# Sixteen gate tiles moved between the near keys and the near values of a hybrid decoder block

## The chip, the cores and the metric

The kernel runs on the 8 cores of one Trainium2 chip. Every core runs the same program on its own 128 output tokens; the cores don't talk to each other. The metric is the device time of the slowest core, in microseconds (us). PE is TensorE, ACT ScalarE, DVE VectorE, POOL GpSimd; SP's queue issues the loads of the weights.

## What is computed

One decoder block on x of 1024 tokens by 1024 features, float32, with two branches side by side, then a SwiGLU layer and a last RMSNorm:

```
proj = rmsnorm(x) @ w_in        # aq ak av gq gk gv gr glr ga gb
attn = dilated_attention(rope(aq), rope(ak), av)   # 3 groups of 4 heads, head size 128
       # group 0: window 128, dilation 1 (near);  1: 512, 4;  2: 2048, 16; merged by softmax sums
log_a = log_sigmoid(glr @ w_gate_lr + b_gate) / 16 # per head and feature
gla  = rmsnorm(gla_chunked(gq, gk, gv, log_a)) * silu(gr)   # S_t = diag(a_t) S_{t-1} + k_t^T v_t; o_t = q_t S_t
x    = x + (sigmoid(ga) * (attn @ w_branch_a) + sigmoid(gb) * (gla @ w_branch_b)) @ w_out
x    = x + (silu(g) * u) @ w_ffn_down           # g, u = split(rmsnorm(x) @ w_ffn_in)
out  = rmsnorm(x)
```

## The kernel before

**Who computes what.** A core owns every fourth token of one half of the sequence (128 tokens) and sees a window of 1024 positions that ends with them. `ht` is that window's x by feature, `h3` every fourth token of it. Groups 1 and 2 use `h3`; near attention (group 0) uses the last 640 positions of `ht` (`NEAR`), and the gated linear branch all 1024.

**Tiles of weights.** All weights (and x itself, later, by token) come as tiles ("units") of 128 x 1024 float32, 512 KB each. SP loads a tile into `raw`, ACT rounds it to `whi` (L1033), DVE forms `wlo = raw - whi` over `raw` (L1390), and PE multiplies three times: hi by lo, hi by hi, lo by hi. Activations are split the same way, so a "gate tile" costs PE six matmuls of 512 columns (L606 to L608 for values, L583 to L585 for the core's own tokens, L629 for keys).

**One plan, four queues.** `unit_plan` writes the order of the tiles and `slot_plan` gives each one a buffer (slot): the one that came free first. SP waits on `multiplied`, which counts the tiles that PE is done with. ACT and DVE have the order written out by hand: `round_until(n)` and `split_until(n)` stand between their other work and bring the tiles forward to n. Each engine does what it has in program order; waits are on counting semaphores. In PE's program small jobs are put between the steps of a large product (`after`, `before`: step number to job).

**The order before**, with PE's place: keys k1, queries, values, k2, ..., q0; near keys k0 (4 tiles, 8 steps, from 96.1 us, each step waiting for `ht_ready`), then the spread of 1/rms to rows (`spread_rstd`), the low-rank product `glr` (L775), near values v0 (4 tiles, 8 steps, with the logits of the first decay gate and the near scores between the steps), linear keys gk0 to gk3 (one head and one tile each), each followed by `decayed_scores` of a head, then the gates gr0, gr1, ga0, ga1 (4 tiles each, L583 to L585), then for each of 8 feature blocks c the product of the scores with x (`scores_times_x`, L911) and of that with the values' weights (`times_values`, L924), with two tiles of gb0, gb1 between them for c = 1 to 4, then the branch, output and feed-forward weights.

**Slots.** Before x, six slots of 8 KB per partition turn round (plus four borrowed ones at the very start); from x on twelve, later fourteen, in memory that ht and the scores' inputs leave.

**On ACT and DVE in this part.** ACT: `square_row` (sums for 1/rms), `round_all` (ht_hi; POOL makes ht_lo, L466), `soft_gate(h)` (|z|, relu, exp, ln with table loads, L1191 to L1201), `decays_of_keys`, `decays_of_queries`, `round_scores`. DVE: `rotate_keys` (L1424 to L1436), into which `scale_low_rank` and `split_low_rank` (L1508, L1515) are set, `mask_scores`, `log_decays(h)` (L1577 to L1596), `decay_keys(h)`, `decay_queries(h)` (L1606 to L1628), `keep_causal(h)`, `split_scores(h)` (L1637 to L1648). The wait of PE before the x products is for `at_ready`, which `split_scores(3)` ends.

## Time and profile before

| | |
|---|---|
| median of 3 runs | 478.6 us (477.7 to 479.04) |
| the profiled execution | 476.5 us, of which its slowest core's span is 474.5 us (cores 465.2 to 474.5) |
| busy in the span | PE 440.4 us (93%), PE's weight loads 369.9, DVE 336.7 (71%), ACT 310.4 (65%), POOL 55.3 |
| chain that ended last | PE 65%, DVE 22%, DMA 8%, ACT 3% |
| moved by DMA | 103.99 MB, mean 219 GB/s |

All times are of the slowest core in one profiled execution and count from its first instruction. "Idle before" is an engine's gap ahead of an instruction, with what ended it. Busy times of PE overlap from one matmul to the next, so the time from one start to the next counts, not the mean of one. In the tables by stretches the busy times stand in the order PE, PE's weight loads, DVE, ACT, POOL; the clock is the granted one as a share of full speed, and the DMA share is the mean over 16 DMA engines.

### The profile page before, as it was taken

The page shows a single profiled execution, that of the slowest core. Times are in us where ns is not written, and L with a number is a line of the kernel's source. Part 1 is how long each engine was busy: PE and PEld are TensorE (multiplying, and loading weights), DVE is VectorE, ACT ScalarE, POOL GpSimd, SP SyncE. Part 2 cuts the span into 40 slices and gives each one's busy share as a digit, 9 for nine tenths or more (in the row PEclk, how much of TensorE's full clock was granted, in tenths as well). Part 3 has the DMA queues.
Part 4 walks back from the last instruction along what each step waited for, and adds up shares of the span by engine and source line. Part 5 has one row for each costly group of instructions (what it writes and reads, how often), then busy time and mean ns, then how long its engine had stood idle before and what let it go on. Part 6 is the DMA issues. An engine that isn't in the chain of part 4 may idle for free.

```text
span 474.5 us, 5789 instructions; the slowest of 8 cores (465.2 to 474.5 us)
## 1 busy us (share of the span) xinstructions
PE 440.4 (93%) x2216; PEld 369.9 (78%) x2216; DVE 336.7 (71%) x424; ACT 310.4 (65%) x429; POOL 55.3 (12%) x80
## 2 busy tenths in 40 slices
PE   2969999799999999999995998999999899999994
PEld 2948997689977779888873887888867678888882
DVE  2558668970169285677679765755599999989874
ACT  4564768868721946647947754745667788778773
POOL 1100003504600004141232200000000000000000
PEclk9979999999999999988988899999999999999998
DMA  7999939847511211011055679997899999999961
GB/s 211 284 335 334 318 138 320 287 158 241 183 51 50 80 54 50 13 62 46 3 142 221 222 229 303 340 349 278 260 294 316 334 295 337 342 339 311 325 267 44
DMA packets 29403, 103.99 MB, mean 219 GB/s; under 512 B 3616, under 2 KB 3744, under 8 KB 29376
## 3 DMA queue, kind: packets, MB, share of 16 engines
q1 hardware_dynamic: 27504, 97.66, 62.9%
q10 hardware_dynamic: 1152, 4.19, 2.7%
q0 software_dynamic: 720, 1.77, 1.2%
q8 instruction: 17, 0.28, 0.3%
q14 instruction: 10, 0.08, 0.1%
HBM read 103.09 MB, written 0.52 MB: 218 GB/s over the span
## 4 chain that ended last, share of the span: by engine, by line
PE 65%; DVE 22%; DMA 8%; ACT 3%; SPq 2%; issue 1%; DVEq 0%; ACTq 0%
PE ps L629 18%; DVE wlo L1390 11%; PE ps L583 7%; PE ps L585 6%; PE ps L584 6%; PE ps L911 6%; DMA raw<-wstream 4%; DMA x_sub<-xtok 4%; PE ps L924 2%; PE ps L608 2%; PE ps L607 2%; PE ps L606 2%; PE ps L1000 2%; PE ps L640 2%; PE ps L1002 2%; PE ps L1001 2%
## 5 line engine op out<-in xcount | busy, mean ns | idle before, releaser
L1390 DVE TENSOR_TENSOR wlo<-raw,whi 128x1024 fp32r<-128x1024 f32 x170 | 205.7, 1254 | 46.4 <-ACT whi L1033 45.8
L1033 ACT ACTIVATE whi<-raw 128x1024 fp32r<-128x1024 f32 x170 | 170.1, 1054 | 32.7 <-DMA raw<-wstream 31.9
L583 PE MATMUL ps<-wlo,h_hi 128*128 128x512 f32 x168 | 69.9, 416 | 13.5 <-DVE wlo L1390 13.5
L584 PE MATMUL ps<-whi,h_hi 128*128 128x512 f32 x168 | 68.0, 405 | 0.0
L585 PE MATMUL ps<-whi,h_lo 128*128 128x512 f32 x168 | 67.9, 404 | 0.0
L583 PEld LDWEIGHTS ps<-wlo,h_hi 128*128 128x128 f32 x168 | 33.2, 198 | 23.7 <-DVE wlo L1390 16.7
L585 PEld LDWEIGHTS ps<-whi,h_lo 128*128 128x128 f32 x168 | 33.0, 197 | 7.4
L584 PEld LDWEIGHTS ps<-whi,h_hi 128*128 128x128 f32 x168 | 33.3, 198 | 6.4
L629 PE MATMUL ps<-ht_lo,whi 128*128 128x512 f32 (+3 forms) x128 | 37.4, 374 | 0.0
L629 PE MATMUL ps<-ht_hi,whi 128*128 128x512 f32 (+3 forms) x128 | 36.0, 363 | 0.0
L629 PE MATMUL ps<-ht_hi,wlo 128*128 128x512 f32 (+3 forms) x128 | 36.0, 363 | 0.0
L466 POOL TENSOR_TENSOR ht_lo<-xt_raw,ht_hi 128x1024 fp32r<-128x1024 f32 x8 | 20.8, 2598 | 81.1 <-ACT ht_hi L1071 81.1
L629 PEld LDWEIGHTS ps<-ht_hi,whi 128*128 128x128 f32 x128 | 23.4, 193 | 3.6
L629 PEld LDWEIGHTS ps<-ht_hi,wlo 128*128 128x128 f32 x128 | 23.4, 193 | 3.5
L629 PEld LDWEIGHTS ps<-ht_lo,whi 128*128 128x128 f32 x128 | 23.3, 197 | 2.9
L911 PE MATMUL ps<-at_hi,wlo 128*128 128x512 f32 (+1 forms) x64 | 22.8, 356 | 0.0
L911 PE MATMUL ps<-at_hi,whi 128*128 128x512 f32 (+1 forms) x64 | 22.8, 355 | 0.0
L911 PE MATMUL ps<-at_lo,whi 128*128 128x512 f32 (+1 forms) x64 | 22.4, 350 | 0.0
L1000 PE MATMUL ps<-wlo,hid_hi 128*128 128x512 f32 x44 | 18.2, 413 | 0.7 <-DVE hid_lo L1780 0.7
L1298 ACT ACTIVATE ah_hi<-ps,vecs 128x512 fp32r<-128x512 f32 x8 | 5.5, 685 | 20.3 <-PE ps L911 20.3
L1002 PE MATMUL ps<-whi,hid_lo 128*128 128x512 f32 x44 | 17.2, 392 | 0.0
L1001 PE MATMUL ps<-whi,hid_hi 128*128 128x512 f32 x44 | 17.2, 391 | 0.0
(267 smaller groups left out, 831.3 us busy)
## 6 DMA issues: line engine op xcount, KB each, us to landing
raw<-wstream SPq DMA_DIRECT2D x162, 512.0 KB, 7.3
xt_raw<-xt SPq DMA_DIRECT2D x8, 512.0 KB, 9.8
x_all<-xtok ACTq DMA_DIRECT2D x8, 512.0 KB, 4.9
raw<-xblk SPq DMA_DIRECT2D x8, 512.0 KB, 9.2
x_raw<-x3t SPq DMA_DIRECT2D x4, 256.0 KB, 8.0
x_sub<-xtok SPq DMA_DIRECT2D x2, 512.0 KB, 16.3
x<-xtok SPq DMA_DIRECT2D x1, 512.0 KB, 12.4
gain_sb<-gain SPq DMA_DIRECT2D x1, 512.0 KB, 13.9
```

The source lines that it names most:

```text
L466: pool.tensor_tensor(ht_lo[:, c, :], xt_raw[:, c, :], ht_hi[:, c, :].bitcast(F32), ALU.subtract)\
L583: pe.matmul(dst, x_hi[:, k, :], w_lo[:, kk, :], start=first, stop=False)
L584: pe.matmul(dst, x_hi[:, k, :], w_hi[:, kk, :], start=False, stop=False)
L585: mm = pe.matmul(dst, x_lo[:, k, :], w_hi[:, kk, :], start=False, stop=last)
L606: pe.matmul(bank(b), x_hi(k, t), w_lo[:, kk, :], start=(k == 0), stop=False)
L629: mm = pe.matmul(flat[:, at:at + m], a[:, kk, cols], x(k, at - h * width, m), start=at // HALF not in opened, stop=(k == KC - 1 and a is w ...
L911: mm = pe.matmul(dst[:, :, q:P], a[:, t, :], s[:, t, :, q:P], start=(t == 0 and s is at_lo), stop=(t == KC - 1 and a is x_lo), skip_group_ ...
L1000: pe.matmul(bank(4 + half), x_hi, w_lo[:, kk, :], start=first, stop=False)
L1001: pe.matmul(bank(4 + half), x_hi, w_hi[:, kk, :], start=False, stop=False)
L1002: mm = pe.matmul(bank(4 + half), x_lo, w_hi[:, kk, :], start=False, stop=last)
L1033: act.activation(whi[SLOT[u]][:, :], raw[SLOT[u]][:, :], ACT.Copy).then_inc(rounded, 1)
L1390: dve.tensor_tensor(wlo[s][:, :], raw[s][:, :], whi[s][:, :].bitcast(F32), ALU.subtract)\
```

## The change

- The plan of tiles. gr0 (4 tiles) goes into k0 (after its steps 5 and 7), gr1 after the low-rank product, ga0 and ga1 between the steps of v0. gb0 and gb1 come right after gk3, ahead of x, no longer between the values products.
- All sixteen are multiplied into bank 0, one half after the other, and copied raw by ACT, scaled by 1/rms (`own_copy`), to `silu_r` and `sig_a`, which lie where slot 5 was. Silu and sigmoid are applied later, each on a whole row.
- From k0 on five slots turn round instead of six. Three more are free after gk3 (`KEYS_SLOTS`), six more at x.
- Near attention is banded. Query block b of 32 queries (of four) sees only keys 128b to 128b + 255 of the 640: scores, mask and exponentials are 256 wide for each head, 8 turns take the place of 20, and the output sums two key tiles for each block.
- `decayed_scores` is cut into four parts, put between steps 4 to 7 of the next key tile (head 3: between gb tiles).
- The orders on ACT, DVE and POOL follow. The logits of heads 1 to 3 come one place earlier. ACT writes the decays of the queries to `mid_exp` and `beg_exp`, buffers of their own.

```diff
+GATE_SLOT = 5
+KEYS_SLOTS = (6, 7, 8)
+RESIDUE_SLOTS = (9, 10)
+DECAY_SLOTS = (11, 12, 13, 14)
...
-    for name in ("k1", "gq", "v1", "q1", "k2", "q2", "v2", "q0", "k0", "v0"):
+    for name in ("k1", "gq", "v1", "q1", "k2", "q2", "v2", "q0"):
         add(name, 4)
+    plan.extend((("k0", 0), ("k0", 1), ("k0", 2), ("gr0", 0), ("gr0", 1), ("k0", 3), ("gr0", 2), ("gr0", 3)))
+    add("gr1", 4)
+    for j in range(4):
+        plan.append(("v0", j))
+        plan.extend((f"ga{j // 2}", 2 * (j % 2) + i) for i in range(2))
     for h in range(HEADS):
         add(f"gk{h}", 1)
-    for name in ("gr0", "gr1", "ga0", "ga1"):
+    for name in ("gb0", "gb1"):
         add(name, 4)
...
+        if n == START_K0:
+            del free[GATE_SLOT]
+        if n == FIRST["gb0"]:
+            free.update({s: LAST["gk3"] for s in KEYS_SLOTS})
+        if n == FIRST["x"]:
+            free.update({s: LAST["gb1"] for s in (*RESIDUE_SLOTS, *DECAY_SLOTS)})
...
+            def near_scores():
+                for h in range(HEADS):
+                    for blk in range(4):
+                        mm = pe.matmul(ps[blk * BLOCK:(blk + 1) * BLOCK, 1 + h // 2, h % 2 * BAND:(h % 2 + 1) * BAND],
+                                       q_t[0][:, h * P + blk * BLOCK:h * P + (blk + 1) * BLOCK],
+                                       k0[:, h, blk * P:blk * P + BAND], start=True, stop=True)
...
-                   {3: lambda: gate_logits(0), 5: lambda: near_scores(0), 7: lambda: near_scores(2)})
+                   {2: first_logits, 3: near_scores, 4: lambda: own("ga0", 0, (2, 3)), 5: second_logits,
+                    6: second_branch_gates, 7: turn_near_probs})
+            own("ga1", 0, (2, 3))
...
+                for h in range(HEADS):
+                    for t in range(2):
+                        for blk in range(4):
+                            mm = pe.matmul(ps[blk * BLOCK:(blk + 1) * BLOCK, 0, h * HD:(h + 1) * HD],
+                                           pt0[:, (2 * h + t) * P + blk * BLOCK:(2 * h + t) * P + (blk + 1) * BLOCK],
+                                           v0[:, blk + t, h * HD:(h + 1) * HD], start=(t == 0), stop=(t == 1))
...
+            gla_keys(0, {2: near_output, 3: third_logits})
+            gla_keys(1, {1: turn_attention, **decayed(0, 4)})
+            gla_keys(2, {1: lambda: gate_logits(3), **decayed(1, 4)})
+            gla_keys(3, decayed(2, 4))
             pe.wait_ge(z_read, HEADS)
+            own("gb0", 0, (0, 1, 2))
+            for part, (name, j) in enumerate((("gb0", 3), ("gb1", 0), ("gb1", 1), ("gb1", 2))):
+                own(name, int(name[2]), (j,))
+                decayed_part(3, part)
+            own("gb1", 1, (3,))
...
 # ACT
-            round_until(LAST["k0"] + 2)
+            round_until(START_K0 + 4)
             square_row(0)
             for t in range(1, 5):
                 square_row(t)
                 round_all(3 + t)
...
+                round_until(START_K0 + 4 + t)
...
+            round_until(LAST["gr1"] + 1)
+            own_copy("gr", 0, output_row)
             round_gate(0)
+            round_until(FIRST["ga0"])
...
+            round_until(FIRST["v0"] + 5)
             act.wait_ge(k_ready, 3)
             soft_gate(0)
+            round_gate(1)
+            round_until(FIRST["v0"] + 6)
+            exps(0, 3, p0)
...
+            round_until(FIRST["v0"] + 9)
+            soft_gate(1)
+            round_gate(2)
+            round_until(FIRST["v0"] + 12)
...
+            round_until(FIRST["gb1"] + 2)
             round_scores(3)
+            round_until(LAST["gb1"] + 2)
+            act.activation(output_row, output_row, ACT.Silu).then_inc(gates_ready, 1)
+            act.activation(sig_a[:, :], sig_a[:, :], ACT.Sigmoid).then_inc(gates_ready, 1)
...
 # DVE
-            ahead("k0")
+            split_until(START_K0 + 9)
             def scale_low_rank():
                 dve.wait_ge(glr_done, 1)
...
                 split_gate(0)
+                split_until(LAST["gr1"])
             def split_low_rank():
...
+                split_until(FIRST["ga0"])
...
+            split_until(FIRST["v0"] + 5)
+            mask_scores(0, 3, banks(1, 2).rearrange("p (h n) -> p h n", h=HEADS), p0, mask0[:, :], 3 * HEADS)
...
+            split_gate(1)
             log_decays(0)
+            split_until(FIRST["v0"] + 8)
             combine_shares()
             combine_residue()
...
             decay_queries(0)
+            split_until(FIRST["v0"] + 9)
             split_gate(2)
             log_decays(1)
+            split_until(FIRST["gk0"] + 2)
+            combine_near()
...
+            split_until(FIRST["gk1"] + 5)
             keep_causal(1)
+            log_decays(3)
             decay_keys(2)
             decay_queries(2)
+            split_scores(1)
+            split_until(FIRST["gk2"] + 5)
             keep_causal(2)
             decay_keys(3)
             decay_queries(3)
+            split_scores(2)
+            split_until(FIRST["gb1"] + 2)
             keep_causal(3)
             split_scores(3)
```

## Rows read from the trace of the kernel before

**Rows 1.** Table by stretches: stretch, length, busy (count) by engine, clock, DMA, GB/s.
```profile
132.00:190.00 58.00, 57.48 (x281) 47.24 (x279) 39.53 (x52) 29.43 (x40) 5.94 (x14) 1.00 0.17 56
235.90:288.50 52.60, 44.46 (x209) 36.42 (x208) 38.38 (x54) 33.84 (x52) 10.13 (x13) 0.90 0.66 204
```

**Rows 2.** PE's waits, 95 to 290 us: total, times, longest.
```profile
PE ps L583 <- DVE wlo L1390: 6.2, 2, 5.7
PE ps L924 <- DVE ah_lo L1695: 2.0, 1, 2.0
```

**Rows 3.** Chain that ended last: start, us, what (last row after 290).
```profile
101.43 3.85 PE ps L629 x24
...
158.05 2.16 PE ps L802 x8
...
185.77 4.46 PE ps L856 x40
...
193.42 5.45 PE ps L629 x24
...
202.08 0.89 PE ps L829 x8
...
206.25 4.21 PE ps L629 x12
...
299.02 4.57 PE ps L911 x24
```

**Rows 4.** PE's instructions in order of time, 201 to 206 us.
```profile
203.04 0.29 PE L835 MATMUL ps<-q_beg,k_end 128*64 128x16 f32 x2
```

**Rows 5.** DMA issues, 132 to 200 us: count, KB each, median us to landing.
```profile
raw<-wstream SPq DMA_DIRECT2D x5, 512.0 KB, 3.3
```

**Rows 6.** ACT in order of time, a row's square to the next ht_hi.
```profile
118.70 1.04 ACT L1059 ACTIVATE x_all<-x_all 128x1024 f32<-128x1024 f32 x1
...
121.43 1.06 ACT L1071 ACTIVATE ht_hi<-xt_raw 128x1024 fp32r<-128x1024 f32 x1
```

**Rows 7.** POOL in order of time, ht_lo after that ht_hi.
```profile
122.57 2.41 POOL L466 TENSOR_TENSOR ht_lo<-xt_raw,ht_hi 128x1024 fp32r<-128x1024 f32 x1 [1.29 <-ACT ht_hi L1071]
```

**Rows 8.** DVE in order of time: rotation, log_decays, decays, first and last each.
```profile
135.74 2.82 DVE L1424 TENSOR_TENSOR k<-ps,rstd_b 128x2560 f32<-128x2560 f32 x1
...
149.18 1.22 DVE L1515 TENSOR_TENSOR glr_t<-glr_full,glr_t 64x1024 fp32r<-64x1024 f32 x1
...
199.35 1.23 DVE L1577 SCALAR_TENSOR_TENSOR log_a<-log_a,soft 128x1024 f32<-128x1024 f32 x1 [3.02 <-ACT soft L1199]
...
203.85 1.22 DVE L1596 TENSOR_TENSOR soft<-b_cum 128x1024 f32<-128x1024 f32 x1
...
252.69 1.21 DVE L1606 TENSOR_TENSOR k_end<-ps,k_end 128x1024 f32<-128x1024 f32 x1
...
256.59 0.28 DVE L1628 TENSOR_TENSOR q_l<-q_beg,vecs 128x32 f32<-128x32 f32 x2
```

**Rows 9.** ACT in order of time: soft_gate(0), first and last.
```profile
153.33 1.12 ACT L1191 ACTIVATE soft<-ps,vecs 128x1024 f32<-128x1024 f32 x1 [6.56 <-DVE k L1436]
...
161.60 0.20 ACT L1201 ACTIVATE stats<-stats 128x1 f32<-128x1 f32 x1
```

**Rows 10.** ACT and DVE, the last head's scores: first and last.
```profile
271.80 1.14 ACT L1226 ACTIVATE at_hi<-ps,stats 128x128 fp32r<-128x128 f32 x4 [0.85 <-PE ps L842]
...
274.22 1.14 DVE L1648 SCALAR_TENSOR_TENSOR at_lo<-at_own,stats,at_hi 128x128 fp32r<-128x128 f32 x4
```

**Rows 11.** The table by stretches around PE's waits; columns as in rows 1.
```profile
25.00:30.00 5.00, 1.45 (x7) 0.87 (x6) 2.05 (x4) 3.45 (x5) 0.00 (x0) 0.82 1.00 335
30.00:35.00 5.00, 5.00 (x12) 3.94 (x13) 3.59 (x4) 3.17 (x3) 0.00 (x0) 0.50 1.00 330
85.00:90.00 5.00, 2.76 (x16) 1.96 (x15) 5.00 (x3) 4.47 (x7) 2.88 (x1) 1.00 0.79 235
258.00:264.00 6.00, 5.94 (x15) 4.67 (x16) 4.72 (x5) 2.58 (x3) 2.15 (x1) 0.53 0.30 84
```

More of the change, by code:

```diff
@@ L43 @@
 NEAR_T = NEAR // P
+BAND = 2 * P
+BLOCK = P // 4
 ROPE = HD // 4
@@ L429, in _ @@
                     sp.dma_start(xt_raw[:, k, :], xt[k]).then_inc(xt_loaded[k], 16)
-                if n == LAST["ga0"]:
+                if n == LAST["gb1"]:
                     sp.wait_ge(multiplied, LAST["gk3"] + 1)
@@ L586, in token_unit, with own @@
                 mm.then_inc(multiplied, 1)
-            def own(name, b):
-                for j in range(4):
+            def own(name, b, parts=range(4)):
+                for j in parts:
                     token_unit(name, j, bank(b), h3_hi[:, :, P:SUB], h3_lo[:, :, P:SUB])
@@ L753, in second_output, with first_output_gates @@
                 residue_output(2, 0)
+            def first_output_gates():
+                pe.wait_ge(o_copied, 2)
+                own("gr0", 0, (0, 1))
             def spread_rstd():
@@ L758, in spread_rstd @@
                 spread_rows(diag[:, :, :].rearrange("p t n -> p (t n)"), 1, S, rows_done)
+                own("gr0", 0, (2, 3))
             pe.wait_ge(v_ready, 4)
@@ L778, in _ @@
             mm.then_inc(glr_done, 1)
+            pe.wait_ge(own_copied, 1)
+            own("gr1", 0)
             def gate_logits(h):
@@ L846, in turn_near_probs @@
-            def turn_near_probs():
-                pe.wait_ge(probs_ready, 3 * HEADS)
+                if part == 0:
+                    pe.wait_ge(gla_scaled, h + 1)
+                    pe.wait_ge(keys_scaled, h + 1)
+                    pe.wait_ge(levels_scaled, h + 1)
+                    if h == 0:
+                        pe.wait_ge(z_read, 3)
+                    else:
+                        pe.wait_ge(at_ready, 2 * h - 1)
+                        pe.wait_ge(own_kept, h)
+                    for t in range(4):
+                        pe.matmul(ps[:, 6, t * P:(t + 1) * P], k_end[m][:, t * P:(t + 1) * P], q_l0[:, :],
+                                  start=True, stop=True)
+                elif part < 3:
+                    for t in (2 * part - 2, 2 * part - 1):
+                        pe.matmul(ps[:, 7, t * P + 32 * t:t * P + 32 * t + 32], k_mid[m][:, t * P:(t + 1) * P],
+                                  q_mid[:, 32 * t:32 * t + 32], start=True, stop=True)
+                        q = 32 * t + OWN_CH
+                        pe.matmul(ps[0:CH, 7, t * P + q:t * P + q + OWN_CH],
+                                  k_end[m][:, HALF + t * P:HALF + t * P + CH], q_beg[:, q:q + OWN_CH],
+                                  start=True, stop=True)
+                else:
+                    for blk in range(2):
+                        at = 2 * blk * P + 64 * blk + 32
+                        pe.matmul(ps[:, 7, at:at + 32], k_l2[:, blk, :], q_l2[:, blk, :], start=True, stop=True)
+                    for t in range(2):
+                        mm = pe.matmul(ps[:, 7, t * P + 64:(t + 1) * P], k_l1[:, t * P:(t + 1) * P], q_l1[:, :],
+                                       start=True, stop=True)
+                    mm.then_inc(at_done, 1)
@@ L1666, in _ @@
                               attn_hi[:, :, :].bitcast(F32), ALU.subtract).then_inc(attn_split, 1)
-            decay_keys(1)
-            split_until(FIRST["gk1"] + GLA_AHEAD)
+            split_until(FIRST["gk0"] + 5)
             dve.wait_ge(gla_mask_loaded, 16)
             keep_causal(0)
+            decay_keys(1)
             decay_queries(1)
             split_scores(0)
-            split_gate(3)
-            log_decays(2)
+            split_until(FIRST["gk1"] + 5)
             keep_causal(1)
-            split_scores(1)
+            log_decays(3)
             decay_keys(2)
             decay_queries(2)
-            split_until(FIRST["gk2"] + GLA_AHEAD)
+            split_scores(1)
+            split_until(FIRST["gk2"] + 5)
             keep_causal(2)
-            log_decays(3)
-            split_until(FIRST["gr1"] + 2)
-            split_scores(2)
             decay_keys(3)
             decay_queries(3)
-            ahead("gr0")
-            ahead("gr1")
-            split_until(LAST["ga1"])
+            split_scores(2)
+            split_until(FIRST["gb1"] + 2)
             keep_causal(3)
```

310 lines of the change are left out of this document (127 added, 183 removed).

## The prediction

> **What bounds the kernel now.** I read the page's slices first: PE is busy in nearly every one, so the question is where it isn't and where it is slow. The table by stretches [rows 1] shows two different middles. In 132 to 190 us (keys k0 just done, values v0) PE has work for 57.5 of 58 us while the DMA engines are 17% busy. In 235.9 to 288.5 us (mostly the gate tiles gr0, gr1, ga0, ga1) PE works 44.5 of 52.6 us, at a mean granted clock of 0.90. The wait list [rows 2] names the gaps: 6.2 us for wlo of a weight tile, and 2.0 us for ah_lo ahead of the first values product. So PE bounds the stretch up to gk3's end, and the arrival of tiles (DMA, ACT's whi, DVE's wlo, in that order) bounds the gate stretch. The end of the kernel, from wa0 on, keeps its instructions and I leave its time alone.
>
> The reader should fix one number: what lies between the end of the fourth key tile gk3 (235.9) and the first values product (288.5), 52.6 us. A matmul of 512 columns costs 0.227 us (24 in 5.45, [rows 3]), a gate tile of six 1.37. The work in the stretch is 16 x 1.37 = 21.9, two sets of decayed scores at 4.1 (202.1 to 206.2, [rows 3]), and the two products x0 and x1 at 4.6 each: 39.3. Lost are 13.3 us, by waits and by the half clock after them. Two more sets of decayed scores, at 202 and 219 us, are followed by slow matmuls: 12 in 4.21 us [rows 3] for 2.73, so 1.5 lost each. Recoverable in all: 16.3 us.
>
> **PE's own work.** The gate products are the same ones, moved. Near scores go from 4 heads x 640 columns (2.16 for two heads, 4.3 in all, [rows 3]) to 16 products of 32 queries x 256 keys. The bound from above is by columns: 4096 against 2560, 6.9 us. From below it is what the smallest matmuls take: each product leaves two records, and L856's 40 of 128 columns come at 0.11 each; L835's pair, with 64 weight columns and 16 moving ones, is no cheaper (0.29, [rows 4]). The 32 records then need 3.5. I take 6.9, since at 256 columns they are nearer to L802's. The near output goes from 20 products (40 records, 4.46, [rows 3]) to 32 (64 records): 64 x 0.11 = 7.1; half of it, 3.6, is the lower bound should neighbours overlap. I take 7.1. Twenty turns at 0.11 become eight: -1.3. Sum: +2.6 +2.6 -1.3 = +3.9.
>
> The 32-query blocks write partitions 0, 32, 64 and 96. The rows show no narrow matmul cheaper than 0.11. The Trainium skill ("TensorE: Matmul & The Clock Gate", Part 3: Packing small matmuls) says that small matmuls whose outputs start at such partitions sit in different column groups and run at the same time; an estimate by that page is 1.7 for the scores and 1.8 for the output. No row of before shows it.
>
> **What the new order costs.** ACT and DVE work in program order, so a tile that is rounded late holds back everything written behind it. I laid the new order out from the start of k0 (96.1, unchanged), with durations from rows: 3.3 us from issue to landing [rows 5], 1.0 for whi, 1.15 for wlo. "v0 part 2" is the third tile of v0. Durations are rounded to 0.1.
>
> 1. *Last step of k0.* With slot 5 gone, tile gr0 part 3 may load only when k0 part 2 is multiplied, at 123.1 (as before; nothing new precedes it). It lands at 126.8 with SP's issue. ACT rounds it ahead of square_row(4) and round_all(7), which take 3.8 [rows 6] and so end at 131.6; POOL's ht_lo takes 2.4 [rows 7]: 134.0. PE is there at 123.1 + 2.7 (gr0 parts 0, 1) + 3.85 (a step of k0, [rows 3]) = 129.6. Wait 4.4. The squares 5 to 7 and the root follow, the diagonal is ready at 139.1, PE at 138.0: 1.1.
> 2. *gr1 and v0 part 0.* The spread ends 140.9. ACT copies rstd_b and rounds gr1 part 1; DVE can start k0's rotation at 144.1. From its first product to glr_t's end it took 135.7 to 150.4 [rows 8], 14.7 us; now two splits are inside it (2.3), and the splits of gr1 part 2 and of v0 part 0 stand behind glr_full and behind glr_t: 155.8 and 162.1. PE, with gr0 parts 2, 3 and the low-rank product (32 x 0.227), wants them at 153.6 and 158.5. Waits 2.2 and 3.6.
> 3. *v0 part 2.* v0 part 0 is done 6.8 later, 168.9. ACT rounds ga0 part 3, freed by it (173.6), then runs soft_gate(0), 8.4 with its table loads [rows 9]; z is read at 175.8 (PE 0.3 early). DVE masks the near scores, splits gate 1, runs log_decays(0), 5.6 [rows 8], and only then splits v0 part 2: 192.0. PE is there at 188.9. Wait 3.1.
> 4. *ga1 part 2.* The same loop with soft_gate(1) and log_decays(1): 8.5 + 0.3 + 0.6 + 5.6 + 1.15 from 196.4 give 212.7; PE, after v0 parts 2 and 3, two gate tiles, logits and turns, comes at 209.7. Wait 3.0.
> 5. *Decayed scores in parts.* They come after step 4 of the key tile, 6.8 us after the previous set. For head 2, DVE stands behind keep_causal (0.7), log_decays(3) (5.6, now ahead of the keys), decay of keys and queries (4.2, [rows 8]) and half of split_scores (1.1): 11.6. Wait 4.8. For heads 0 and 1 the chain is short enough.
> 6. *gb0, gb1.* The four tiles of gb1 load only when gk3 is multiplied. The first is split behind split_scores(2): 1.4 after PE wants it, and 0.4 is lost on the scores' low half. gb1 part 3 is rounded behind round_scores(3) and split behind split_scores(3): at_done, 3.5 as in 271.8 to 275.3 [rows 10], and 1.15. Nothing covers it: 4.8. (Before, four ga1 tiles of PE work did.)
> 7. *First values product.* ACT has two new table loads with silu and sigmoid on whole rows, then four roundings, before ah_hi(0): 2.0, as now.
>
> Sum of the waits: 5.5 + 5.8 + 3.4 + 3.0 + 4.8 + 6.6 + 2.0 = 31.1. Where the work on ACT and DVE grows (eight copies of 0.6), it lies in these chains or beside PE. The eight gb tiles taken out between the values products save there the 10.9 they cost here. The weight stream behind is ahead in both.
>
> Clock: a wait of 3.6 us before 30 and the one of 5.66 us before 258 are followed by clock 0.50 and 0.53, one of about 2.2 in all between 85 and 90 leaves 1.00 [rows 11]. The half clock from 258 to 264 cost 2.9. Four of the new waits are 3.6 or longer; behind two of them a DVE or ACT chain absorbs part (1.7 and 0.9 left), so 0 to 8.4, or 14 if the waits of 3.0 and 3.1 count too. I take 4.
>
> **The sum.** -16.3 + 3.9 + 31.1 + 4 = +22.7 on the profiled execution's 476.5 us (span 474.5 and 2.0 around it): 499.2. The median shown is 2.1 above that execution: 501.3.
>
> **Rivals.**
> - *Blocks side by side.* Scores 1.7, output 1.8. Only part shows: the scores lie in the loop of point 3, where v0 part 2 then waits 6.3 for DVE at 189.8 instead of 3.1. 6 us less: 495. For it: four different partition ranges in a row. Against: the 0.11 floor [rows 3, 4].
> - *The waits overlap.* Tiles land earlier or chains run faster, and half the waits go: +18.7 - 15.5, so about 482. For it: nine of twelve waits are under 4.4 us and rest on sums of many short steps.
> - *The other side: the tiles are ready.* If DVE's splits of points 2 to 4 are never late, PE runs through as it does in 101 to 240 now, and the gate stretch's loss goes: 478.6 - 16.3 + 3.9 and the waits of points 5 to 7 cut to their uncovered core (3.6 after at_done, 2): 472; with everything hidden, 466. It decides where the added waits and clock stay under 12.4 us. For it: DVE is busy 39.5 of 58 us there [rows 1], so it has the time on average. Against: the order, not the load, makes them late.
> - *Nothing changes:* waits and gains cancel, 478 to 480.
>
> **How the numbers follow.** Forecast (waits as computed, narrow matmuls serial) 0.55, 490 to 512; side by side 0.17, 486 to 506; half the waits 0.10, 481 to 489; cancel 0.03; faster 0.15, 464 to 477. The likeliest gives 501. The top end is +18.7 + 14 = 511.3 on the median; the low end, 479, takes in the case of half the waits and leaves out 0.15 below and a little above. Measurement tells about 0.3% (1.4 us) from no change: slower 0.82, same 0.03, faster 0.15.
>
> **What will show it.** In the wait list of after: PE waits for wlo at gr1 part 2, v0 parts 0 and 2, ga1 part 2 and gb1 part 3 (the longest), a wait for POOL's ht_lo in k0's last step, one for at_lo or q_l in gk3. Fewer or shorter ones make me wrong. Scores and outputs show their price in PE's own rows: 64 output records in 7 us or in under 2. The gap from gk3's end to the first values product should be about 34 us; from the start of k0 to gk3's end about 189 where it was 139.8.

## The result: 4.8% slower, as forecast, with two errors in the forecast that cancel

The changed kernel takes 500.64 us (median of 4 runs, 499.85 to 503.17) where the kernel before takes 478.15 beside it: ratio 1.0479, 95% interval 1.0443 to 1.0515. The forecast was 501.0. The total was right by luck: two of its terms were wrong by 8.3 and 9.3 us, in opposite directions, and the rest of this text is mostly about them. The profiled executions are further apart than the medians (503.17 less 476.5 is 26.7, the medians' difference 22.5), and the forecast was of 22.7.

In some executions two or more cores ran at 0.92 of the clock or less and ended late: below, the executions that this lengthened clearly are left out of medians and ratios and those cores out of figures by core, and the whole time says little for "gr0 part 3 rounded later" (two such cores in every execution) and "scores in one part" (in two of three).

Of the changed kernel's page, the span and, by slices, PE's load and clock:

```profile
span 501.2 us, 5852 instructions; the slowest of 8 cores (490.1 to 501.2 us)
...
PE   2979999899797795979998786999999999999994
...
PEclk9979999999889897999999598999999999999999
```

The weak slices have moved: from one block after gk3 to six places from 130 us to 320 us. The table by stretches, first from k0's first product to gk3's last, then to the first values product, then to the end; after it four short stretches, each beginning with or just behind a wait of PE (columns as in [rows 1], which hold the same middle stretch of before):

```profile
97.30:290.40 193.10, 167.22 (x868) 138.57 (x869) 107.35 (x159) 108.21 (x161) 40.88 (x58) 0.93 0.33 98
290.40:324.50 34.10, 27.85 (x137) 23.10 (x136) 22.17 (x39) 21.82 (x35) 4.19 (x4) 0.90 0.90 265
324.50:501.20 176.70, 165.92 (x802) 135.71 (x802) 140.34 (x154) 119.35 (x157) 0.00 (x0) 1.00 0.86 277
...
165.00:170.00 5.00, 4.38 (x13) 3.49 (x14) 5.00 (x4) 1.50 (x2) 0.00 (x0) 0.66 0.20 67
195.00:200.00 5.00, 4.98 (x13) 3.92 (x14) 4.82 (x9) 1.91 (x4) 3.38 (x7) 0.54 0.06 15
279.00:284.00 5.00, 5.00 (x18) 4.35 (x18) 1.83 (x4) 0.00 (x0) 0.00 (x0) 0.50 0.00 0
312.00:317.00 5.00, 5.00 (x15) 4.00 (x16) 1.95 (x2) 4.94 (x6) 2.28 (x1) 0.64 0.97 329
```

The first and the last of these stretches in the kernel before:

```profile
96.10:235.90 139.80, 138.77 (x722) 118.08 (x721) 83.56 (x137) 87.59 (x134) 30.14 (x49) 0.98 0.24 81
...
288.50:474.50 186.00, 176.11 (x850) 145.05 (x850) 149.24 (x162) 127.10 (x167) 0.00 (x0) 0.99 0.89 296
```

The first stretch has 193.1 us where it had 139.8 (forecast 189), the second 34.1 where it had 52.6 (forecast 34), the last 176.7 where it had 186.0. With a start 1.2 later that is the whole difference of the spans, 501.2 less 474.5. The DMA share is 0.33 in the first stretch where it was 0.24, and 0.90 in the second. PE's waits name other engines. The head of the wait list from 95 to 325 us (total, times, longest, as in [rows 2]):

```profile
PE ps L590 <- DVE wlo L1423: 9.5, 4, 4.7
PE ps L614 <- DVE wlo L1423: 9.1, 2, 5.8
PE ps L865 <- DVE at_lo L1679: 5.5, 2, 4.9
...
```

Where they are, in PE's instructions by time (start, duration; in brackets the wait ahead):

```profile
125.74 0.50 PE L590 MATMUL ps<-wlo,h_hi 128*128 128x512 f32 x1 [1.22 <-ACT o L1194]
...
135.72 0.90 PE L637 MATMUL ps<-ht_lo,whi 128*128 128x512 f32 x2 [3.14 <-POOL ht_lo L471]
...
159.25 0.50 PE L590 MATMUL ps<-wlo,h_hi 128*128 128x512 f32 x1 [2.35 <-DVE wlo L1423]
...
165.62 0.79 PE L614 MATMUL ps<-wlo,ht_hi 128*128 128x512 f32 x1 [3.31 <-DVE wlo L1423]
...
180.92 1.93 PE L811 MATMUL ps<-k,q_t 128*32 128x256 f32 x32
...
195.02 0.79 PE L614 MATMUL ps<-wlo,ht_hi 128*128 128x512 f32 x1 [5.81 <-DVE wlo L1423]
...
216.67 0.50 PE L590 MATMUL ps<-wlo,h_hi 128*128 128x512 f32 x1 [1.56 <-DVE wlo L1423]
...
225.60 1.96 PE L895 MATMUL ps<-v,pt 128*32 128x128 f32 x64 [1.81 <-ACT sig_a L1205]
...
278.91 2.04 PE L865 MATMUL ps<-q_l,k_end 128*128 128x128 f32 x8 [4.87 <-DVE at_lo L1679]
...
311.74 0.79 PE L590 MATMUL ps<-wlo,h_hi 128*128 128x512 f32 x1 [4.69 <-DVE wlo L1423]
```

Three things are to be seen. First, the waits stand where they were forecast, most at the forecast size. Second, the 32 score products and the 64 output records take 1.93 and 1.96 us, not 6.9 and 7.1. Third, the first record behind a long wait tells the clock: 0.50 behind waits of 2.35 and 1.56, 0.79 behind those of 3.31, 5.81 and 4.69, where the stretches above show 0.54 to 0.66; the eight records behind 4.87 take 2.04 where 1.13 is usual (0.50 in 279 to 284).

### The profile page after: what moved, and what is told of

The parts are those of the page before. It is cut to its first block, busy times and chain, and to the rows that moved or that the text cites. A ratio compares the mean times of both kernels' runs of the same rounds, so it can differ in the third digit from the quotient of the medians.

```text
span 501.2 us, 5852 instructions; the slowest of 8 cores (490.1 to 501.2 us)
## 1 busy us (share of the span) xinstructions
PE 442.0 (88%) x2244; PEld 367.7 (73%) x2244; DVE 334.4 (67%) x423; ACT 311.0 (62%) x431; POOL 59.9 (12%) x80
## 4 chain that ended last, share of the span: by engine, by line
PE 49%; DVE 20%; DMA 10%; ACT 8%; issue 6%; POOL 4%; SPq 1%; ACTq 0%; DVEq 0%; POOLq 0%
PE ps L637 12%; DVE wlo L1423 9%; PE ps L947 7%; DMA raw<-wstream 7%; PE ps L590 4%; PE ps L592 4%; PE ps L591 4%; DMA x_sub<-xtok 4%; PE ps L960 2%; PE ps L614 2%; PE ps L616 2%; PE ps L615 2%; PE ps L1031 1%; DVE b_cum L1617 1%; PE ps L1033 1%
## 5 line engine op out<-in xcount | busy, mean ns | idle before, releaser
L1064 ACT ACTIVATE whi<-raw 128x1024 fp32r<-128x1024 f32 x170 | 171.9, 1055 | 56.1 <-DMA raw<-wstream 55.8
L591 PE MATMUL ps<-whi,h_hi 128*128 128x512 f32 x168 | 66.9, 398 | 0.0
L637 PE MATMUL ps<-ht_lo,whi 128*128 128x512 f32 (+3 forms) x128 | 39.1, 388 | 3.6 <-POOL ht_lo L471 3.1
L614 PE MATMUL ps<-wlo,ht_hi 128*128 128x512 f32 x40 | 17.8, 445 | 9.1 <-DVE wlo L1423 9.1
L947 PE MATMUL ps<-at_lo,whi 128*128 128x512 f32 (+1 forms) x64 | 22.7, 355 | 0.0
L1673 DVE COPY_PREDICATED at_own<-gla_mask,ps 128x512 f32<-128x512 int32 x4 | 3.0, 746 | 27.1 <-PE ps L880 27.1
```

The costliest lines, as they stand in the source:

```text
L591: pe.matmul(dst, x_hi[:, k, :], w_hi[:, kk, :], start=False, stop=False)
L614: pe.matmul(bank(b), x_hi(k, t), w_lo[:, kk, :], start=(k == 0), stop=False)
L637: mm = pe.matmul(flat[:, at:at + m], a[:, kk, cols], x(k, at - h * width, m), start=at // HALF not in opened, stop=(k == KC - 1 and a is w ...
L947: mm = pe.matmul(dst[:, :, q:P], a[:, t, :], s[:, t, :, q:P], start=(t == 0 and s is at_lo), stop=(t == KC - 1 and a is x_lo), skip_group_ ...
L1064: act.activation(whi[SLOT[u]][:, :], raw[SLOT[u]][:, :], ACT.Copy).then_inc(rounded, 1)
```

## The experiments

The start of k0 shifts by some us from core to core and run to run, so beside the ratio I give PE's time from k0's first product to the first values product in the profiled execution: on the slowest core, and as the median of the cores. The last column is the median of the cores' spans over all executions of a kernel.

| kernel | median, us | ratio to before (95%) | k0 to values: slowest core | median of cores | median core span |
|---|---|---|---|---|---|
| before | 478.15 | 1 | 192.4 | 190.4 | 471.6 |
| changed | 500.64 | 1.0479 (1.0443 to 1.0515) | 227.2 | 225.3 | 496.0 |
| blocks one after another | 504.89 | 1.0591 (1.0557 to 1.0625) | 229.9 | 229.2 | 500.2 |
| scores in one part | 498.09 | 1.0424 (1.0354 to 1.0494) | 223.2 | 219.3 | 489.8 |
| log_decays(3) later | 504.46 | 1.0577 (1.0541 to 1.0613) | 230.1 | 227.7 | 498.4 |
| v0 part 2 split early | 503.58 | 1.0551 (1.0504 to 1.0599) | 229.4 | 226.3 | 497.9 |
| gr0 part 3 rounded later | 504.26 | 1.0584 (1.0553 to 1.0615) | 228.3 | 225.9 | 494.2 |
| gr1, v0 part 0 early | 493.05 | 1.0337 (1.0284 to 1.0391) | 219.7 | 217.6 | 486.8 |
| gb1 part 3 early | 498.87 | 1.0458 (1.0399 to 1.0517) | 227.4 | 223.5 | 492.8 |
| log_decays(3) later, POOL too | 498.12 | 1.0455 (1.0297 to 1.0613) | 223.6 | 224.0 | 492.6 |
| all orders mended | 491.05 | 1.0285 (1.0249 to 1.0321) | 217.5 | 214.8 | 485.6 |
| waits filled | 506.66 | 1.0613 (1.0545 to 1.0681) | 233.8 | 230.8 | 501.7 |
| waits filled, mended | 495.36 | 1.0416 (1.0370 to 1.0462) | 219.7 | 219.7 | 490.4 |
| before, near part banded | 471.06 | 0.9874 (0.9831 to 0.9917) | 186.3 | 184.5 | 465.9 |

### Do the 32-query blocks run side by side?

```diff
-                for h in range(HEADS):
-                    for blk in range(4):
+                for blk in range(4):
+                    for h in range(HEADS):
```
(and the same for the output: `blk` outermost)

> The changed kernel with the loops of the banded near products turned round: all products of one 32-query block before the next block, so that neighbours write the same partitions. Same products, same result. Theory A (neighbours on different partitions run at the same time): the 32 records of the near scores go from 1.9 us to about 6.8, the 64 of the near output from 2.0 to about 7. The scores' 4.9 us come out of PE's wait of 5.8 us before v0 part 2 and mostly don't show; the output's 5 us do: about +4 to +6 us on the changed kernel. Theory B (narrow products are simply cheap): both keep their times and the kernel its.

PE's rows of this kernel:

```profile
181.94 4.59 PE L811 MATMUL ps<-k,q_t 128*32 128x256 f32 x32 [0.42 <-ACT log_a L1237]
...
196.05 0.50 PE L614 MATMUL ps<-wlo,ht_hi 128*128 128x512 f32 x1 [3.17 <-DVE wlo L1423]
...
226.61 5.96 PE L895 MATMUL ps<-v,pt 128*32 128x128 f32 x64 [0.24 <-ACT sig_a L1205]
```

The same products in another order cost 5.96 for 1.96, and 4.59 for 1.93: 6.7 us of PE work. So in the changed kernel's order neighbours do overlap, which is theory A. (The score products add to nothing, so sums into the same place, one right behind the other, are not what slows them.) The wait at v0 part 2 fell from 5.81 to 3.17 at the same time, and the near output's from 1.81 to 0.24; what is left is 4.3 us in the medians. Note 3.17: it is what the forecast computed for serial blocks (3.1), and 5.81 is near what it computed for blocks side by side (6.3). Part of that agreement is chance, as the forecast had the serial scores at 6.9 us and they took 4.59.

### The decayed scores in one part

```diff
-                return {first_k + part: lambda part=part: decayed_part(h, part) for part in range(4)}
+                return {KC - 1: lambda: [decayed_part(h, part) for part in range(4)]}
```

> The changed kernel with the four parts of the decayed scores of heads 0 to 2 all after step 7 of the key tile, as before the change. Theory A (DVE's program order makes the wait): head 2's scores are asked for 10.9 us after the previous set instead of 6.8, DVE's chain of 11.6 us leaves a wait under 2 us where 4.9 stood, and the half clock behind it goes: 6 to 9 us less. Theory B (the parts keep PE's clock up): the slow matmuls that followed each whole set in the kernel before come back, 1.5 us for each of three, and eat half of it: 2 to 4 us less.

No wait of PE is left before head 2's scores, as that set now begins three steps later. But the half clock came back elsewhere. Here are the stretches in and behind head 2's set in this kernel, and in and behind head 0's in the kernel before, where the sets stood whole too:

```profile
279.00:283.00 4.00, 4.00 (x32) 3.61 (x31) 1.83 (x4) 0.00 (x0) 0.00 (x0) 1.00 0.11 37
284.00:287.00 3.00, 3.00 (x9) 2.33 (x8) 3.00 (x5) 3.00 (x10) 0.82 (x1) 0.50 0.99 356
```
```profile
202.00:205.00 3.00, 3.00 (x26) 2.73 (x24) 2.97 (x6) 0.00 (x0) 1.89 (x3) 1.00 0.57 198
206.00:209.00 3.00, 3.00 (x9) 2.42 (x9) 0.72 (x1) 2.52 (x4) 0.31 (x2) 0.50 0.01 3
```

PE did not stand still in any of them, and the clock fell to 0.50 all the same, behind a set of narrow records (16 to 128 columns). It did so behind two of the three whole sets here and behind three of four in the kernel before (202, 219 and 236 us), at 1.7 us each. In the changed kernel, with the sets in parts between wide products, it did not (1.00 in 236 to 252 and in 258 to 268). So theory B holds: the parts keep the clock up, and by that they pay for some of the wait that they bring. From k0 to the first values product the kernel is 4.0 us shorter on the slowest core, 6.0 on the median one. The intervals of the ratios overlap (2.6 us between the medians).

### Head 3's logarithms behind head 1's split

```diff
             keep_causal(1)
-            log_decays(3)
             decay_keys(2)
             decay_queries(2)
             split_scores(1)
+            log_decays(3)
```

> The changed kernel with DVE's log_decays(3) behind the decay of keys and queries and the split of head 1's scores, instead of ahead of them; nothing else moves. Theory A (program order): head 2's scores no longer wait (4.9 us, and the clock of 0.58 in the ten us behind it, worth about 4): 6 to 9 us less. Theory B (the wait only moves on): log_decays(3), POOL's sums and ACT's decays of head 3 now end later and head 3's scores wait for them after gk3: within 2 us of the changed kernel.

Both theories missed: 504.46, and the wait grew to 7.78. Rows of POOL and PE in that kernel by time, from POOL's first sum for head 3 to PE's scores:

```profile
276.87 0.19 POOL L518 COPY stats<-b_cum 128x2 f32<-128x2 f32 x1 [20.93 <-DVE b_cum L1617]
...
278.83 0.18 POOL L522 TENSOR_TENSOR stats<-b_cum 128x1 f32<-128x1 f32 x1
...
280.10 0.61 POOL L541 TENSOR_TENSOR k_l<-k_end,stats 128x256 f32<-128x256 f32 x1
...
281.64 2.05 PE L865 MATMUL ps<-q_l,k_end 128*128 128x128 f32 x8 [7.78 <-issue]
```

POOL's program has `sum_chunks(3)` ahead of `level_keys(2)`. It stood 20.93 us for head 3's b_cum, and head 2's keys, which PE needs, had been ready since 270.0. The step had been moved on DVE's queue alone, and on POOL's the work that waits for it stood ahead of something urgent.

```diff
# GpSimd
-            sum_chunks(3)
             level_keys(2)
+            sum_chunks(3)
             level_keys(3)
```

> As the kernel that moved head 3's logarithms behind head 1's split (504.46 us, wait at head 2's scores 7.78), and GpSimd builds head 2's level keys ahead of head 3's chunk sums. Theory A (GpSimd's order was what made that one slower): the wait at head 2's scores at 278.9 falls from 4.87 in the changed kernel to under 1.5 us, the clock stays higher behind it, and the time is 495 to 498. Theory B (VectorE's work ahead of head 2's scores is too long even without the logarithms, 9.5 us against 6.8): the wait is 2.5 to 4 us and the time 499 to 500.5. Theory C (it moves to head 3): the wait at 278.9 falls but that at 297.6 (0.61 in the changed kernel) grows to 3 us or more, time 498 to 501.

With both the wait before head 2's scores is gone; 3.6 us are won on the slowest core's path and 1.3 on the median core. Theory C came closest: head 3's scores now wait 3.35 for head 2's low half, which stands in DVE's order behind head 3's keys, and these wait for the late logarithms. PE's row:

```profile
290.79 1.62 PE L865 MATMUL ps<-q_l,k_end 128*128 128x128 f32 x8 [3.35 <-DVE at_lo L1679]
```

The whole time, 498.12 with an interval of 3 points, decides nothing; the median core span is 3.4 shorter.

### v0 part 2 split ahead of gate 1 and of head 0's logarithms

```diff
             dve.wait_ge(restart_loaded, 16)
+            split_until(FIRST["v0"] + 6)
             split_gate(1)
```

> The changed kernel with v0 part 2 split on DVE ahead of gate 1's split and log_decays(0), instead of behind them. PE's wait of 5.8 us before v0 part 2 and the half clock behind it (about 2.5 us) should go. Theory A (each wait is a loss of its own): 6 to 8 us less. Theory B (the loop of soft_gate, log_decays, POOL's sums and ACT's decays sets the pace): soft_gate(1) still starts when head 0's keys are decayed, so PE waits the same time later, before ga1 part 2 (1.6 us becomes 5 to 7): at most 3 us less.

PE's row at ga1 part 0 here:

```profile
203.64 0.79 PE L590 MATMUL ps<-wlo,h_hi 128*128 128x512 f32 x1 [5.54 <-ACT sig_a L1205]
```

The wait of 5.8 went (0.55 is left), and one of 5.5 took its place: ga1 part 0 writes the bank that ACT copies ga0's result from, and that copy stands in ACT's order behind head 0's decays, which wait for the sums of the logarithms. From k0 to values it is 2.2 us slower on the slowest core. That is theory B in kind, at another place than it named.

### gr0 part 3 rounded behind the last tile of ht

```diff
-                round_until(START_K0 + 4 + t)
+                round_until(START_K0 + 4 + t - (t == 3))
```

> ScalarE rounds gr0's part 3 after the last of k0's hidden tiles instead of ahead of it; nothing else changes. In the changed kernel TensorE waits 1.22 us at 125.74 and 3.14 us at 135.72 (for ht_lo of GpSimd) in k0's last step. Theory A (the prediction's point 1: the wait is ScalarE's 2.4 us of rounding that stands ahead of the hidden tile in its order): the 3.14 us fall to under 1 us, and the kernel gains 2 to 3 us against 500.6, to 498 to 499, unless gr0 part 3, which is needed next, comes late by the same amount. Theory B (the step is bound by the landing of the hidden rows or by GpSimd's own 2.4 us split): the wait stays within 0.5 us of 3.14 and the time stays at 500 to 501.

On core 1, ACT's row and PE's:

```profile
130.50 1.06 ACT L1064 ACTIVATE whi<-raw 128x1024 fp32r<-128x1024 f32 x1 [4.08 <-DMA raw<-wstream]
...
138.07 3.78 PE L657 MATMUL ps<-diag,ones 128*128 128x512 f32 x4 [6.03 <-DVE diag L1523]
```

The wait for ht_lo is gone, so its cause was ACT's order as forecast. But the next tile's rounding, which stands ahead of the squares for 1/rms, now finds its tile not landed (4.08), and the spread waits 6.03 for the diagonal. From k0 to values the median core is 0.6 us slower, and the median core span is 1.8 us shorter. So a gain is not shown, nor a loss.

### gr1 and v0 part 0 early

```diff
# ScalarE, ahead of its wait for rows_done
+            round_until(START_K0 + 9)
# VectorE, in the keys' rotation
-                split_until(LAST["gr1"])
+                split_until(LAST["gr1"] + 1)
```

> ScalarE rounds gr1's part 1 ahead of its wait for the row sums of the norm, and VectorE splits v0's part 0 together with gr1's parts, ahead of turning the low-rank gate. In the changed kernel TensorE waits 2.35 us at 159.25 (gr1 part 2) and 3.31 us at 165.62 (v0 part 0). Theory A (the order of the two engines sets these waits, the prediction's point 2): the two together fall from 5.7 to under 2.5 us, and TensorE runs at the full clock after 165.6, a gain of 3 to 4 us, to about 497. Theory B (the five buffers set them: a tile can only land when its buffer's last reader is done, whatever the order): both waits stay within 0.7 us and the time stays at 500 to 501. Theory C (the wait moves): the two fall, but the first of the queries' or the first near scores' wait at 178 to 181 grows by 1.5 us or more, and the time is 499 to 501.

PE's row at gr1 part 2:

```profile
156.39 0.50 PE L590 MATMUL ps<-wlo,h_hi 128*128 128x512 f32 x1 [0.48 <-DVE wlo L1424]
```

The waits of 2.35 and 3.31 fell to 0.48 and to none that the list shows, and with them the half clock behind v0 part 0. It gains 7.5 us from k0 to values, 7.6 in the medians: more than the 5.2 of waiting that went. Theory A, and with more gain than it expected (about 497).

### gb1's last part ahead of head 3's scores

```diff
-            round_until(FIRST["gb1"] + 2)
+            round_until(LAST["gb1"])
```
(and the same for `split_until`)

> ScalarE rounds and VectorE splits gb1's last part (part 3) ahead of head 3's scores instead of behind them. In the changed kernel TensorE waits 0.85 us at 299.55 and 4.69 us at 311.74 (gb1 part 3), and its clock is low after it. Theory A (the tile landed in time and stands behind the scores' split in the order of the engines, the prediction's point 6): the 4.69 us fall to under 1 us; head 3's low halves come later by the rounding and the split of one part, so the wait at 299.5 grows by at most 2 us; net gain 2.5 to 4.5 us, to 496 to 498. Theory B (the tile lands late: its buffer is freed only when gb1's earlier part has been used): the wait for gb1 part 3 stays at 4 to 5 us, and the scores of head 3 or the exponentials are held up behind it, time 501 to 504.

PE's rows:

```profile
311.32 0.47 PE L947 MATMUL ps<-at_lo,whi 128*128 128x512 f32 x1 [3.31 <-issue]
...
323.12 0.36 PE L960 MATMUL ps<-wlo,ah_hi 128*128 128x256 f32 x1 [0.71 <-DVE ah_lo L1732]
```

The wait at gb1 part 3 is gone, but the first product of scores with x needs head 3's low half and x's split, which DVE makes right then: 3.31 + 0.71 of the 4.69 come back. The expectation had not named that neighbour. The medians are 1.8 us apart, and the ratios' intervals overlap.

### All orders mended together

The edits to gr1 and v0 part 0 and to gb1 above, log_decays(3) with POOL's order, v0 part 2 early, and for that

```diff
+            own_copy("ga", 0, sig_a)
             decays_of_keys(0)
             decays_of_queries(0)
-            own_copy("ga", 0, sig_a)
```

> The changed kernel with every order that can be mended: gr1 part 1 rounded and v0 part 0 split early, v0 part 2 split ahead of the split of gate 1 and of head 0's logarithms with ScalarE copying ga0's result ahead of head 0's decays, head 3's logarithms behind head 1's split with GpSimd's level keys of head 2 ahead of its chunk sums, gb1 part 3 rounded and split ahead of head 3's scores. Theory A (the new time is waits by program order, each of which can be taken away): the waits at gr1 part 2, v0 part 0, v0 part 2 and head 2's scores, 16.3 us in the changed kernel's profile, fall to under 5 us and the half clock after them with it: 500.6 less 14 to 17, 484 to 487; still slower than before, since k0's last step, the near output and the output products keep theirs. Theory B (a wait only moves, as it did when v0 part 2's split alone was put ahead): new waits of 4 us or more show at ga0 part 2, gate 1's logits or the near output, and the time is 491 to 496, that of the first mended order alone.

491.05, at the lower end of theory B's times: 9.7 us less from k0 to values, of which the early gr1 and v0 part 0 alone had brought 7.5. PE's rows:

```profile
196.41 0.80 PE L614 MATMUL ps<-wlo,ht_hi 128*128 128x512 f32 x1 [4.33 <-DVE wlo L1424]
...
209.60 0.50 PE L590 MATMUL ps<-wlo,h_hi 128*128 128x512 f32 x1 [2.80 <-DVE wlo L1424]
...
284.03 2.04 PE L865 MATMUL ps<-q_l,k_end 128*128 128x128 f32 x8 [3.35 <-DVE at_lo L1680]
```

The wait before v0 part 2 is 0.53 now, and it has walked on, to v0 part 3 and ga1 part 2. The orders tried here don't mend this place, and the likely reason is that ACT and DVE have a soft gate, logarithms and decays of two heads to bring forward while tiles arrive one by one in five buffers.

### The clock by itself: the waits filled

In each long wait PE multiplies ahead of its real wait, from resident data: 64 rows of the identity by a block of zeros of it, adding zero to a bank that is being summed, or writing one that is overwritten next.

```diff
+            def fill(b, count, start=False):
+                for _ in range(count):
+                    pe.matmul(bank(b), ident[0:64, :], ident[0:64, 64:128].rearrange("p (a n) -> p a n", a=1).to_broadcast([64, 8, 64]),
+                              start=start, stop=start, skip_group_check=True)
```

> The changed kernel with its waits kept, but TensorE does not stand still in them: ahead of k0's last step (3), gr1 part 2 (2), v0 part 0 (3), v0 part 2 (6), head 2's scores (5) and gb1 part 3 (4) it multiplies the identity by zeros, 512 columns of f32 each, by the row of the norm's spread 0.945 us each; they add zero or write what is overwritten, so the result is the same. They last 21.7 us where the waits last 25.2 in the changed kernel's profile. Theory A (half clock comes from TensorE's standing still, and cost 13 us between 97 and 324 us, not the 4 taken): the stretches behind v0 part 0, v0 part 2, head 2's scores and gb1 part 3 show a granted clock of 1.00, and the time falls by 7 to 11 us to 490 to 494. Theory B (the half clock has another cause than idle time, such as load on the chip): the clock in 280 to 290 us stays near 0.6 and the time stays at 500 to 502. Theory C (fillers that begin late push real work): every tile is reached later by up to 0.9 us, 502 to 505.

Slower, 506.66, and its rows say why:

```profile
191.06 0.50 PE L628 MATMUL ps<-wlo,ht_hi 128*128 128x512 f32 x1 [0.48 <-DVE wlo L1443]
...
212.69 0.80 PE L599 MATMUL ps<-wlo,h_hi 128*128 128x512 f32 x1 [3.65 <-DVE wlo L1443]
...
275.39 8.90 PE L580 MATMUL ps<-ident 64*128 64x512 f32 x10 [4.67 <-DVE at_lo L1699]
```

Where the fillers ran in time, the clock held: v0 part 2's first record is 0.50 at 191.06, behind twelve records of fillers in 5.41 us, where it was 0.79. But the time it won was handed back at ga1 part 2, whose tile comes 21.6 us after v0 part 2's in both kernels (212.69 less 191.06, and 216.67 less 195.02): that stretch is set by ACT and DVE, not by PE. And head 2's fillers wrote the scores' bank, so they had to wait for head 1's low half too (4.67) and then ran at half clock for 8.9.

```diff
+                if (name, j) == ("ga1", 2):
+                    fill(0, 3)
...
+                    if h == 2:
+                        fill(GK_BANK[3], 5)
```
(these two against the changed kernel; the other fillers as before)

> As the kernel whose waits were filled with products by zero (506.66 us), with two mendings. Head 2's five fillers now add zero to the accumulator of gk3 and wait for nothing: there they stood behind head 1's scores, since they wrote their bank, so TensorE waited 4.67 us and then ran them at half clock for 8.9. And three fillers stand ahead of ga1 part 2, whose wait had grown to 3.65 us with half clock behind it. Theory A (TensorE's standing still brings the half clock, and half clock costs time wherever no engine behind it is the limit): every stretch of 10 us from 160 to 330 us shows a granted clock of 0.95 or more; the chain of VectorE and ScalarE hands v0's gain back, so what falls is the 4.2 us lost in 280 to 290, the 2 behind gb1 part 3 and about 1 behind v0 part 0: 492 to 494.5, 1.030 to 1.035 of before. Theory B (another cause): the clock stays under 0.8 behind head 2's scores and the time is 499 to 503.

PE's rows and two of that kernel's stretches:

```profile
271.79 4.56 PE L580 MATMUL ps<-ident 64*128 64x512 f32 x10
...
276.73 1.13 PE L885 MATMUL ps<-q_l,k_end 128*128 128x128 f32 x8 [0.39 <-DVE at_lo L1699]
```
```profile
210.00:220.00 10.00, 9.14 (x27) 5.82 (x26) 6.68 (x9) 3.12 (x7) 6.50 (x10) 0.83 0.33 109
280.00:290.00 10.00, 10.00 (x52) 8.43 (x53) 4.84 (x11) 3.65 (x10) 1.81 (x3) 1.00 0.44 142
```

Ten fillers' records at 0.46 each where they took 0.89, and 1.00 in 280 to 290 where the changed kernel has 0.58. The core's mean clock is 0.988 against 0.958. To put a size on it I add PE's busy time times (1 - clock) over stretches of 1 us between k0 and the first values product: 7.9 us before, 13.3 changed, 1.7 filled. From k0 to the first values product the slowest core is 7.5 quicker (5.6 on the median core); the rest of the 11.6 turned into waits. In whole time the medians are 5.3 apart and the ratios 0.6 points (3 us), with intervals that overlap a little; 495.36 and 1.0416 are above the 494.5 and 1.035 that theory A expected at most. Theory A holds for the long waits: what PE did before the clock fell was to stand still, and with fillers in those places it no longer fell. Standing still is not the whole of it, though. The clock fell once more here, behind fillers and a wait of 0.85 us (0.83 in 210 to 220), and behind whole sets of narrow scores it falls with no wait at all (above). What brings it down there was not tried by itself.

### The banded near attention on the kernel before

The sixteen narrow score products, 32 output products and eight turns, and every tile where it was.

> The kernel before, with the banded near attention alone: sixteen score products of 32 queries by 256 keys, thirty-two output products, eight turns; every weight tile stays where it was. Theory A (that part is a gain by itself: the stretch 132 to 190 us of the kernel before is bound by TensorE, and the blocks run side by side as in the changed kernel, scores 1.9 for 4.3 us, output 2.0 for 4.5, turns 1.3 less): 6 us less, 471 to 473 where the kernel before takes 478. Theory B (freed time is given back: the next weight tiles or the arrival of the gate tiles after gk3, which was the limit there, don't come earlier, because their loads wait for buffers that free with TensorE's pace): 475 to 478, and the wait of 5.7 us in 246 to 258 grows. Theory C (blocks serial): 478 to 482.

PE's rows:

```profile
182.75 1.95 PE L853 MATMUL ps<-v,pt 128*32 128x128 f32 x64
...
250.93 0.79 PE L585 MATMUL ps<-wlo,h_hi 128*128 128x512 f32 x1 [5.88 <-DVE wlo L1386]
```

471.06, 1.3% faster than before (ratio 0.9874): theory A, and the version that beats both kernels. The gate stretch's wait is 5.88 where it was 5.66, so almost nothing is handed back. This part of the change is worth 6 us on the kernel before. What is left of the change, the moved tiles, their buffers and the scores in parts, costs about 29 together (500.64 less 471.06; 28.9 by the ratios). Of that the parts are 3 to 6, by the scores in one part (2.6 in the medians, 6.0 from k0 to values on the median core). No run gives slot 5 back or moves the tiles with six slots, so what the lost buffer costs by itself stays open.

## The prediction, point by point

**The sum.** With the idle time and the clock loss counted as above, from k0 to the first values product in the profiled executions:

| term | forecast | measured |
|---|---|---|
| idle and half clock of before, removed | -16.3 | -17.1 (9.2 + 7.9) |
| PE's work | +3.9 | -4.4 |
| waits | +31.1 | +32.1 |
| half clock | +4 | +13.3 |
| eight gb tiles moved in (and out below) | 0 | +10.9 - 9.3 |
| start of k0 | 0 | +1.2 |
| sum | +22.7 | +26.7 |

The sum is 4.0 short in the profiled executions. The median agrees (22.5 more) because the changed kernel's profiled execution lies 2.5 above its median and the one of before 1.7 below; so beside the two errors that cancel, the total owes something to that.

The measured waits are the stretches' 227.2 us less PE's busy 195.1; PE's work is busy time less clock loss less the gb tiles, 181.8 - 10.9 against 175.3.

**PE's own work: wrong.** The step that failed is the price of narrow products, serial at 0.11 a record, 6.9 and 7.1 us. They take 1.93 and 1.96; even the serial ones take 4.59 and 5.96. I had the right rival with the right price (1.7 and 1.8) and gave it 0.17, on the ground that no row showed a cheaper product. But no row showed narrow products that write different partitions one after another at all, so the rows were no evidence against it. The Trainium skill ("TensorE: Matmul & The Clock Gate", Part 3: Packing small matmuls) says that small matmuls whose outputs start at partitions 0, 32, 64 and 96 sit in different columns of the array and run at the same time. This trace agrees: an output record takes 0.031 us, against 0.093 when neighbours write the same partitions.

**The clock: wrong.** I took 4 for 0 to 14, because two of the waits were to be absorbed by DVE's chain. The clock fell behind all five waits of 3.1 us or more in the changed kernel, and the loss was 13.3, inside the range and far from what I took. The kernel with the waits filled and mended lost 11.6 less and was 7.5 quicker from k0 to values. Of the 7.9 that the kernel before lost, 2.8 stood behind its wait and 5.1 behind whole sets of scores; I had seen two of these, and the parts of the new order did remove them. The absorption that I argued is real (ga1 part 2 comes 21.6 us after v0 part 2 at either clock), but it is smaller than the loss.

**The waits by point.** 1: 4.4 forecast, 1.22 + 3.14 measured, and rounding gr0 part 3 later took the 3.14 away; the spread's 1.1 did not come. 2: 2.2 and 3.6 against 2.35 and 3.31, shown by the early orders. 3: 3.1 against 5.81, near the rival's 6.3, which follows from the narrow products. 4: 3.0 against 1.56, with 1.81 at the near output that I had not seen. 5: 4.8 against 4.87, though the row names at_lo: its last cause is head 1's split, the last of the four items I added up. 6: 0.4, 1.4 and 4.8 against 0.61, 0.85 and 4.69. 7: 2.0 forecast, 0.2 measured; it came back (1.90) in the kernel with the waits filled and mended.

**The rivals.** "Blocks side by side" was true as a mechanism and its 495 wrong as a time, as the clock made up the difference. "The tiles are ready" fell: the waits for wlo are DVE's order. "The waits overlap" fell. That the change is two unequal things, one worth -6 and the other about +29, no rival said.

## What to carry to other kernels

Cost each engine's hand-written order through every queue: four of the mended orders moved a wait to another engine's next item (POOL's sums, ACT's copy, the diagonal, DVE's split for x), and only the one with nothing urgent behind it paid in full. Price a wait of PE with the half clock behind it, unless the stretch behind is set by another engine; resident filler products kept the clock in the long waits where they waited for nothing. Look for the half clock behind whole sets of narrow products too; in parts between wide ones they kept it at 1.00 here. And a change in several parts is priced part by part: here the part that wins is kept without the one that loses.

## What the runs showed of the hardware

POOL's smallest operations are slowed by some of DVE's long instructions. Here are DVE's splits and POOL's sum beside them in the changed kernel's `sum_chunks(0)`, then the same line for head 3, beside a DVE instruction that reads one operand from PE's banks (`ps`):

```profile
193.75 3.49 DVE L1423 TENSOR_TENSOR wlo<-raw,whi 128x1024 fp32r<-128x1024 f32 x3
...
193.84 1.17 POOL L522 TENSOR_TENSOR stats<-b_cum 128x1 f32<-128x1 f32 x1
```
```profile
273.44 1.21 DVE L1638 TENSOR_TENSOR k_end<-ps,k_end 128x1024 f32<-128x1024 f32 x1
...
273.52 0.19 POOL L522 TENSOR_TENSOR stats<-b_cum 128x1 f32<-128x1 f32 x1
```

One column of 128 takes 1.17 us beside DVE's splits, 0.19 beside the instruction that reads `ps`, and 0.18 where DVE was idle (L522 in the rows of head 3's moved logarithms above). So the five steps of `sum_chunks` from L519 to L526 took 5.3 us for head 0, 192.0 to 197.3, and ACT's decays and gate 1's soft gate stand behind them. The likely cause, something that the two engines share for operands such as the splits', was not tried by itself.

The length of a wait alone does not tell whether the clock falls behind it. Behind 2.35 us the first record took 0.50 in the changed kernel, and behind 3.17 us it took 0.50 in the one with the blocks one after another; behind 2.37 us it took 0.79 in the one with gb1 early:

```profile
158.38 0.79 PE L590 MATMUL ps<-wlo,h_hi 128*128 128x512 f32 x1 [2.37 <-DVE wlo L1423]
```
